# Pair stage: the gating product on ScalarE and GpSimd instead of VectorE, the name differences on GpSimd, and the embedding's low part after the first search

**Profile.** The page is one execution under the profiler, slowest core; times in us unless marked ns, Lnnn a source line. Parts: engine busy times, 40 slices in busy tenths (PEclk is TensorE's granted clock), DMA queues, the critical chain, the costliest instruction groups (busy, mean ns, idle before and its releaser), DMA issues.

```text
span 3838.8 us, 58707 instructions
## 1 busy us (share of the span) xinstructions
PE 3433.3 (89%) x19562; PEld 1920.6 (50%) x19562; DVE 2949.7 (77%) x5368; ACT 1512.1 (39%) x2684; POOL 906.6 (24%) x963
## 2 busy tenths in 40 slices
PE   7986679988899686977999999999999999999995
PEld 3545435553465345964455555555454545454542
DVE  3445345555499899958889898988898889898888
ACT  3743244443244344643333333333333334333332
POOL 1210012220032010003233333333333333333323
PEclk9996689998899898889999999999999999999997
DMA  6760368872221004988989898989898899999985
GB/s 263 269 246 14 124 231 276 287 263 78 75 65 47 15 1 121 262 284 317 350 337 365 328 366 337 366 336 354 341 360 340 345 346 356 349 355 349 352 333 186
DMA packets 286281, 996.95 MB, mean 260 GB/s; under 512 B 21168, under 2 KB 124400, under 8 KB 218992
## 3 DMA queue, kind: packets, MB, share of 16 engines
q0 software_dynamic: 110592, 671.14, 46.6%
q1 hardware_dynamic: 175600, 324.66, 23.4%
HBM read 860.45 MB, written 135.27 MB: 259 GB/s over the span
## 4 chain that ended last, share of the span: by engine, by line
PE 21%; DMA 14%; DVE 13%; issue 6%; ACT 1%; DVEq 0%; POOLq 0%; POOL 0%; SPq 0%; ACTq 0%
DMA x_rows<-in_peer_uv,x_index 13%; DVE acc L2124 6%; PE x_ps_a L2265 4%; PE x_ps_a L2260 4%; PE x_ps_a L2261 4%; PE x_ps_v L128 3%; PE x_ps_v L130 3%; PE x_ps_v L129 3%; DVE x_rows L2148 3%; DVE x_w L2161 1%; DVE acc L2130 1%; DVE x_w_lo L2167 1%; DMA x_gate_st<-gate_scratch 1%; ACT x_w L2067 1%; ACT x_w_hi L2073 0%
## 5 line engine op out<-in xcount | busy, mean ns | idle before, releaser
L2019 POOL DMA_INDIRECT x_rows<-in_peer_uv,x_index x512 | 582.2, 1137 | 1073.9 <-DVE acc L2124 935.7
L128 PE MATMUL x_ps_v<-x_v,x_w_hi 128*128 128x512 f16 x1536 | 588.5, 383 | 77.1 <-DVE acc L2130 74.8
L2124 DVE SCALAR_TENSOR_TENSOR acc<-x_rows,x_share,acc 128x1024 f32<-128x1024 f32 x512 | 656.3, 1282 | 0.0
L2260 PE MATMUL x_ps_a<-h_hi,x_u_hi 128*128 128x256 f16 (+1 forms) x2048 | 620.4, 327 | 22.6 <-ACT x_u_hi L2035 16.0
L2261 PE MATMUL x_ps_a<-h_lo,x_u_hi 128*128 128x256 f16 (+1 forms) x2048 | 620.3, 327 | 0.0
L130 PE MATMUL x_ps_v<-x_v,x_w_lo 128*128 128x512 f16 x1536 | 588.4, 383 | 0.0
L129 PE MATMUL x_ps_v<-x_v,x_w_hi 128*128 128x512 f16 x1536 | 588.1, 383 | 0.0
L2055 ACT ACTIVATE x_dots<-x_dots 128x1 f32<-128x1 f32 x512 | 103.6, 202 | 979.0 <-DVE x_dots L2148 979.0
L2148 DVE CUSTOM_DVE_ANT_0 x_rows<-h_lo,x_rows 128x1024 f32<-128x1024 f32 x256 | 312.9, 1222 | 89.6 <-DMA x_rows<-in_peer_uv,x_index 89.4
L2265 PE MATMUL x_ps_a<-h_hi,x_u_lo 128*128 128x256 f16 (+1 forms) x2048 | 375.3, 326 | 0.0
L2148 DVE CUSTOM_DVE_ANT_0 x_rows<-h_hi,x_rows 128x1024 f32<-128x1024 f32 x256 | 312.6, 1221 | 23.1 <-DMA x_rows<-in_peer_uv,x_index 22.1
(11 more groups left out here) (344 smaller groups left out, 6522.7 us busy)
## 6 DMA issues: line engine op xcount, KB each, us to landing
x_u_st<-in_peer_u_t SPq DMA_DIRECT2D x128, 512.0 KB, 7.0
x_v<-v_scratch SPq DMA_DIRECT2D x128, 512.0 KB, 9.6
gate_scratch<-g_out SPq DMA_DIRECT2D x24, 2048.0 KB, 8.8
x_gate_st<-gate_scratch SPq DMA_DIRECT2D x96, 512.0 KB, 6.7
m_v_st<-in_peer_v POOLq DMA_DIRECT2D x72, 512.0 KB, 5.5
v_scratch<-m_v_out POOLq DMA_DIRECT2D x72, 512.0 KB, 4.4
p_v_st<-in_peer_v POOLq DMA_DIRECT2D x46, 512.0 KB, 8.8
v_scratch<-p_v_out POOLq DMA_DIRECT2D x46, 512.0 KB, 7.1
```

The source lines that it names most:

```text
L128: pe.matmul(out, lhs_hi, rhs_hi, start=first, stop=False)
L2019: pool.indirect_dma_start(rows[:, m % RING], None, uv_all, bass.IndirectOffsetOnAxis(ap=index[:, tile % 2, m % PER_TILE:m % PER_TILE + 1], ...
L2124: dve.scalar_tensor_tensor(R.acc[:, DT + tile], rows[:, r, D:2 * D], share[:, s:s + 1], R.acc[:, DT + tile], ALU.mult, ALU.add).then_inc(v ...
L2260: pe.matmul(out, u_hi[:, e, ko], R.h_hi[:, ko, t], start=ko == 0, stop=False)
```

**Old kernel.**

| what | value |
|---|---|
| median of 3 runs | 3855.96 us |
| profiled execution | 3840.38 us, span 3838.8 us |
| mean granted TensorE clock | 0.94 |
| VectorE, TensorE, ScalarE, GpSimd busy, whole span | 77%, 89%, 39%, 24% |
| one pair tile, 1340.50 to 1358.50 us (18.00 us): VectorE, TensorE, ScalarE, GpSimd busy | 16.46, 16.72, 8.32, 2.36 us |
| first pair tile, 1281.00 to 1304.60 us (23.60 us): VectorE busy | 16.94 us |
| VectorE's final products `acc<-acc,x_v`, ten in all: min/median/max | 1.210/1.213/3.324 us |
| TensorE waiting for the gating product, whole pair stage | 18.3 us in 9 waits |

**Computes.**

```python
s = jnp.einsum('thpc,hpkc->thpk', qh, peer_keys)
s_top, i_top = lax.top_k(s, 16)                       # best 16 of 128 keys, twice for each of 8 heads
cand = s_top[:, :, 0, :, None] + s_top[:, :, 1, None, :]
cand_idx = i_top[:, :, 0, :, None] * 128 + i_top[:, :, 1, None, :]
best, pos = lax.top_k(cand.reshape(t, 8, 256), 16)    # best 16 pairs
idx = jnp.take_along_axis(cand_idx.reshape(t, 8, 256), pos, axis=-1)
g = jax.nn.softmax(best, axis=-1)
...
ple = jax.nn.sigmoid(h @ w_pg) * (p @ w_pe)           # the gating product
return layer_norm(ALPHA * h + ffn + ple, ln2_g, ln2_b)
```

**Patch.** VectorE's `gating` is gone. ScalarE copies `ps_p`, scaled, into a new tile `s_p` after its exponential, and GpSimd multiplies `s_g` by `s_p` before its sum. TensorE waits for that copy instead of the product before it writes `ps_p` again. GpSimd also makes the two operations on `jump`, which VectorE made at the start. The subtraction that makes `p_lo` moves behind the first tile's `columns`.

```diff
@@ scalar, in tile
                 act.activation(s_g[:], ps_g[:, s], ACT.Sigmoid, scale=1 / WSCALE).then_inc(sig, 1)
                 act.wait_ge(dif_ok, t + 1)
                 act.activation(ex[:], ex[:], ACT.Exp).then_inc(exp_ok, 1)
+                if not is_first(t):
+                    wait_apart(act, prod, t)
+                wait_apart(act, e_mm, t + 1)
+                act.activation(s_p[:], ps_p[:], ACT.Copy, scale=1 / WSCALE).then_inc(e_ev, 1)
@@ vector
-            def gating(t):
-                wait_apart(dve, sig, t + 1)
-                wait_apart(dve, e_mm, t + 1)
-                dve.scalar_tensor_tensor(s_g[:], ps_p[:], 1 / WSCALE, s_g[:], ALU.mult, ALU.mult).then_inc(prod, 1)
...
-            dve.tensor_copy(jump[:, :, :, 0:1], R.top_i[:, :, :, 0:1]).then_inc(jump_ok, 1)
-            dve.tensor_tensor(jump[:, :, :, 1:TOPK], R.top_i[:, :, :, 1:TOPK], R.top_i[:, :, :, 0:TOPK - 1],
-                              ALU.subtract).then_inc(jump_ok, 1)
             sums(0)
-            dve.wait_ge(p_hi_ok, 1)
-            dve.tensor_tensor(p_lo[:], p_st, p_hi[:], ALU.subtract).then_inc(p_lo_ok, 1)
             first_places(0)
             next_sums(0)
             next_places(0)
             columns(0)
+            dve.wait_ge(p_hi_ok, 1)
+            dve.tensor_tensor(p_lo[:], p_st, p_hi[:], ALU.subtract).then_inc(p_lo_ok, 1)
...
                     sums(t)
-                    gating(t - 1)
                     first_places(t)
...
             tiles(dve, tile)
-            gating(TT - 1)
             turned(TT - 1, (TT - 1) % 2)
@@ gpsimd
+            pool.tensor_copy(jump[:, :, :, 0:1], R.top_i[:, :, :, 0:1]).then_inc(jump_ok, 1)
+            pool.tensor_tensor(jump[:, :, :, 1:TOPK], R.top_i[:, :, :, 1:TOPK], R.top_i[:, :, :, 0:TOPK - 1],
+                               ALU.subtract).then_inc(jump_ok, 1)
+
             def tile(t, s):
+                wait_apart(pool, sig, t + 1)
+                wait_apart(pool, e_ev, t + 1)
+                pool.tensor_tensor(s_g[:], s_g[:], s_p[:], ALU.mult).then_inc(prod, 1)
                 wait_apart(pool, prod, t + 1)
                 pool.tensor_tensor(R.acc[:, t], R.acc[:, t], s_g[:], ALU.add).then_inc(added, 1)
@@ tensor, in tile
-                    pe.wait_ge(prod, t)
+                    pe.wait_ge(e_ev, t)
                 product(t, ps_p, p_hi, p_lo, KO, KP).then_inc(e_mm, 1)
```

More of the change, by code:

```diff
@@ L1484, in best_pairs @@
         p_hi, p_lo = sb("b_p_hi", [P, KP, NT], f16), sb("b_p_lo", [P, KP, NT], f16)
-        s_g = sb("b_s_g", [P, D], f32)
+        s_g, s_p = sb("b_s_g", [P, D], f32), sb("b_s_p", [P, D], f32)
         in_pair = pair[:].rearrange("p s a n -> p (s a n)").bitcast(f32)
@@ L1493, in best_pairs @@
             "dif_ok exp_ok summed share_ok t_mm t_ev t_read".split()]
-        jump_ok, names_ok, picked = sem("b_jump_ok"), sem("b_names_ok"), sem("b_picked")
-        p_in, p_hi_ok, p_lo_ok, g_mm, e_mm, sig, prod, added = [sem("b_" + n) for n in
-            "p_in p_hi_ok p_lo_ok g_mm e_mm sig prod added".split()]
+        jump_ok, iota_ok, names_ok, picked = sem("b_jump_ok"), sem("b_iota_ok"), sem("b_names_ok"), sem("b_picked")
+        p_in, p_hi_ok, p_lo_ok, g_mm, e_mm, e_ev, sig, prod, added = [sem("b_" + n) for n in
+            "p_in p_hi_ok p_lo_ok g_mm e_mm e_ev sig prod added".split()]
         LINKS = 11
@@ L1658, in _ @@
             dve.tensor_copy(iota.rearrange("p a (s n) -> p s a n", s=2),
-                            steps[:].rearrange("p s (a n) -> p s a n", n=1).to_broadcast([P, 2, TOPK, P])).then_inc(jump_ok, 1)
-            dve.wait_ge(jump_ok, 3)
+                            steps[:].rearrange("p s (a n) -> p s a n", n=1).to_broadcast([P, 2, TOPK, P])).then_inc(iota_ok, 1)
+            dve.wait_ge(iota_ok, 1)
             def tile(t, s):
```

**Outcome.** The kernel now needs 0.83% more time.

The changed kernel takes 3879.53 us (median of 7 runs, 3873.14 to 3888.35); the kernel before, timed beside it, 3847.27 us (7 runs). The ratio is 1.0083, with a 95% interval of 1.0071 to 1.0095: some 32 us slower.

A forecast was written before the change was run, and what follows sets the result against it. VectorE was taken to set the pair stage's pace. Savings of 14 and 4.5 us against 37 us of holds gave +18 on 3856, so 3874, lowered to 3872 us since a hold may be missed; 8 in 10 between 3842 and 3886.

The forecast's parts named there:

- Two holds a tile: Pair stage: GpSimd's product and sum hold VectorE's two two-tensor hit operations, 1.7 and 2.0 us a tile, 37 us over ten.
- The gating product's removal: Pair stage, nine tiles after the first: VectorE saves about 1.55 us a tile, 14 us in all.
- The start: Pair stage's start: p_hi wait and name differences leave VectorE, saving 4.5 us (2 to 7); GpSimd's differences can hold first sums.
- the sum of +18: Whole kernel: -14 for the product, -4.5 at the start, +37 for holds, giving +18 us on 3856.
- The rival that fell: Pair stage: 16-bit hits don't contend with GpSimd, only savings remain, about 3836 us; faster by over 0.3% given 0.2.

**Why the prediction was right in its direction and cause, and short in its size.**

**The main cause.** GpSimd's product and sum fall beside VectorE operations that must take turns with GpSimd, and VectorE, which sets the pace of the pair stage, is held. A tile went from 18.0 to about 21.0 us. With the same operations on the same engines, but GpSimd's pair started only after the first candidate search of the next tile, a tile took 16.8 us and the stage 183.2 instead of 221.3 us. In the kernel before, with its one GpSimd sum moved to 0.32 us ahead of the first hit operation and no operation added, the stage took 212.3 instead of 195.7 us. With the gating product back on VectorE the kernel was level with before (ratio 0.9999).

**Two holds a tile, 1.7 and 2.0 us, 37 us in ten tiles: the count held, the size nearly, the operations only in part.** The forecast was that the two hit operations, each of two tensors, would be held. So it was in the second tile alone (4.42 and 4.06 us instead of 2.29 each). In seven tiles the cast of the places (2.25 us instead of 0.29) and the first hit operation (4.3 to 4.4 instead of 2.29) were held, 4.0 to 4.1 us a tile, and the second hit operation was free. In the first and the eighth tile smaller operations were held, most of them of two tensors. What the held operations took longer comes to 40 us in ten tiles, without the hold at the start of the stage. The forecast had GpSimd's product begin level with the cast (near 1321.8 us, where the cast before the change began at 1321.78). It came 0.35 us ahead of it, as ScalarE's copy began 0.22 us after the exponential had begun and not behind its end. That the cast, with one tensor, is held too had not been foreseen: the forecast let one-tensor operations pass.

The Trainium skill, "SBUF — State Buffer", section "Who interferes with whom", says that a VectorE instruction with two SBUF inputs, or a cast in the mode that uses both ports for one tensor, shares a port pair with GpSimd, and that whoever issues first has it for the whole instruction. This trace agrees: in one tile the cast ended 0.15 us after the GpSimd product that had begun before it, and the hit operation 2.15 us after GpSimd's sum, close to its own 2.29 us. In which mode the cast ran, no run here shows.

**The savings were put too high.** The gating product's removal was taken at 1.55 us a tile, from a duration of 1.22 us and a wait of 0.59 before it, of which 0.17 would stay; these figures make 1.64. But 0.59 was the wait of one tile: in nine tiles the waits came to 2.6 us, 0.29 on average. Without holds a tile fell from 18.0 to 16.8 us, so the removal is worth 1.2, some 3 us less over nine tiles. The start was put at 4.5 us; 2.5 came, since VectorE's first candidate sums took 5.30 us instead of 0.87 beside GpSimd's name differences of 4.27 us. The forecast named that hold and gave it too little room. With 3 us less for the product, 2 less at the start and 3 more for the holds, the sum of +18 becomes +26, and the pair stage lost 25.6 us.

**A step that the prediction did not have.** Behind the changed stage the forecast expected nothing. In the second group of the experts, whose code is unchanged, ScalarE stood 10.0 us without any wait that the profile shows (0.6 before), and the group took 71.6 instead of 66.4 us. An unused ScalarE copy per tile, with the gating product on VectorE, brought the same 10.0 us wait; the three kernels without extra ScalarE instructions showed 0.6 or 0.7. So the wait comes with the extra copies; why, stays open. What it adds to the total is not shown: with the unused copy the kernel took 1.0005 of the time before (0.9992 to 1.0017), and the whole experts' stage took between 2092.3 and 2104.8 us in the kernels without the wait, between 2096.5 and 2107.4 in those with it. The ratio of the change stands for 27 to 37 us; 25.6 of them are shown in the pair stage; where the rest arose stays open.

**The rival that fell.** The forecast's way to the faster side was that 16-bit operations would not contend with GpSimd. The 16-bit hit operations did, by 1.8 to 2.1 us each time that one was held.

**Luck in the time itself.** The predicted 3872 us started from a base of 3856 us, where the kernel before measured 3847 in the comparison. The loss was 32 us where 16 had been forecast. The measured 3879.53 us lies within the forecast's 3842 to 3886 only because the base was 9 us too high: from 3856 us a loss of 32 would have given 3888.

**What to carry to other kernels.**

Here, moving work from a full VectorE to an idle GpSimd shortened the stage only when GpSimd's operations ran beside VectorE's searches of one tensor (183.2 us, against 195.7 before and 221.3 as first changed), and even then the gain did not show in the whole kernel (ratio 0.999, 0.9978 to 1.0002). Before such a move, look up in the timeline what VectorE is doing at the moment when GpSimd's operands become ready, and delay GpSimd's start if need be. A hold does not show as idle time: compare the mean duration of an unchanged operation before and after. Extra instructions on one engine came with a wait of 10.0 us in a later loop, so compare the later stages too.

**What was not expected of the hardware.**

- A one-tensor cast of 128x256 was held until a GpSimd product that had begun 0.35 us earlier was done (2.25 us instead of 0.29), while the searches beside GpSimd's pair, also of one tensor, kept their pace: in the kernel with the later product none of the 80 replacing searches took over 220 ns, with a mean of 210 against 208 before.
- The hold goes both ways: GpSimd's product took 3.75 us in the first tile and its sum up to 4.21, instead of 2.35.
- ScalarE's 10.0 us without a visible wait, early in a later stage, came with ten more ScalarE copies much earlier in the program, and stayed away without them.
